# A decoder step on eight cores: six places for the streamed weights, the square chain of the token rows moved ahead, ScalarE empties the last transposes, the first gate and up blocks side by side

## The chip, the cores and the metric

The program runs on the 8 cores of one Trainium2 chip, the same instructions on each core with data of its own. The time of an execution is that of its slowest core, in microseconds of the device. No core waits for another one.

## What is computed

One step of a decoder layer. 2048 prompt tokens are cut into 8 pieces of 256, one for each core; a core also takes one of 8 decoding sequences (4 new tokens, 2048 past ones in 16 pages of a cache). Cut to what matters here:

```python
q, k, v, u, vm = jnp.split(rmsnorm(x, g) @ w_in, ...)          # u, vm through gelu
z = einsum('bqhd,bkhd->bhqk', q, k) * HEAD_DIM ** -0.5 + sb_bias
log_1mb = where(mask, log_sigmoid(-z), 0)
suffix = cumsum(log_1mb, reverse=True) - log_1mb               # stick-breaking
o_sb = einsum('bhqk,bkhd->bqhd', where(mask, exp(log_sigmoid(z) + suffix), 0), v)
o_mlp = u * (causal_spatial_weights @ vm + b_s)                # chunks of 128 tokens
h = x + concatenate([rmsnorm(o_sb, gn_sb), rmsnorm(o_mlp, gn_mlp)]) @ w_out
gate, up = jnp.split(rmsnorm(h, g2) @ w_up, 2)                 # 22 column blocks each
h = h + (gelu(conv3(gate)) * up) @ w_down
h = h + sigmoid(rmsnorm(h, g3) @ w_gate) * (p @ w_proj)
y = rmsnorm(h, g4)
```

D_MODEL is 1024, there are 8 heads of 64, D_FF is 2816, and all is float32. A core needs the keys and values of all tokens before its own, and computes them itself from the tokens, in tiles of 256.

## The kernel before, in words

The instruction streams of the five engines are written out by hand, each in its own function (`sync`, `gpsimd`, `tensor`, `scalar`, `vector`); each engine goes through its stream in order, and semaphores join them. A float32 operand is split into a high part (ScalarE, names ending in `_hi`) and a rest (VectorE, `_lo`), and each product takes three matmuls (`split`, lines L613 to L615). So every weight chunk (128 x 1024, 512 KB) is loaded by SyncE's queue, passed through ScalarE and VectorE, and then read by TensorE.

The stages:

- **Input projection of the core's own tokens.** 20 chunks: four each for K, V, Q, U and VM. K and V chunks stay in `w_hi`, `w_lo` (8 places). The chunks of Q, U and VM pass through four places (`s_land`, `s_hi`, `s_lo`, chunk n in place n % 4). U's chunk c may be loaded when the matmuls of Q's chunk c are done (`q_used`), VM's chunk c when those of U's chunk c are (`u_used`). K begins with `x_land<-x_own` and the first half of chunk 0.
- **Stick-breaking units.** 64 units (tile j of keys, head), n = 8j + head. For unit n TensorE makes the scores (`scores`, L750, L751), ScalarE two sigmoids from them (`rest` L1191, `beta` L1194), VectorE the scan (`rest` L1494), GpSimd the weighing (`weigh`: `beta` L542, `carry` L543). Two units later TensorE transposes the result into bank 3 (`turns(n-2)`, L796), and `turn_out` takes it out: ScalarE the even units (L1200), VectorE the odd ones (L1500). `sums` (L811) multiplies by the values. Between these stand the two halves of a key or value projection of the next tile (`project`). Banks 2 and 7 are shared by small operations in a fixed sequence (`BANK2`, `BANK7`): an operation waits until what stood in the bank before it was read out. For example the transposes of the two tokens before the core's own (`halo_turn`, L827) come at the end of unit 8j + 1; in tile 1 they wait for the square root of the `om` mean (ScalarE L1265), in tile 4 for `few_back`, which VectorE takes out behind its scan and its `turn_out` of unit 33 (L1557).
- **The root of a later tile.** Tile j + 2 needs 1/rms of its 256 tokens. SyncE waits for the values of tile j (`v_ready`), then loads the tokens (`x_land<-x_tiles`, 1 MB) and the first 128 of them as rows (`x_row<-x_rows`, 512 KB). ScalarE squares and sums these rows (`square_rows`, L1104) in the iteration of head 1, which lets the second 128 rows be loaded into the same place, and squares those at head 3. GpSimd takes the root in two parts (`root_of`, L499 to L506), behind the weighing of heads 4 and 5, and TensorE turns it into a row (`root_row`, L640) at head 6.
- **Last tile.** In units 56 to 63 nothing is projected; TensorE runs halves of the output projection (`mlp_half`), VectorE splits their weights (L1385) and adds them to `h` (L1582). Then follow the halves that need the attention's output (`sb_half`), the mean of its squares (L1003), a root (ScalarE L1289), and the feature blocks of `h` one after another: VectorE `x_res` L1666, GpSimd `h` L587, ScalarE `hn_hi` L1296, VectorE `hn_lo` L1653.
- **Feed-forward.** 22 pairs of a gate and an up block; behind the gate block of pair 1 stands the matmul of a mean (L1026) that waits for VectorE's sum L1657. Down projection, embedding gate and final norm follow.

```python
if n >= 1:                                   # turns(n)
    pe.wait_ge(turned_out_dve if (n - 1) % 2 else turned_out_act, (n - 1) // 2 + 1)
```

## Time and profile before

| | us |
|---|---|
| median of three executions | 680.97 |
| lowest, highest | 679.53, 730.69 |
| the profiled execution, its own time | 678.34 |
| its slowest core (0), first to last instruction | 676.8 |
| spans of cores 0 to 7 | 676.8, 670.9, 673.5, 673.5, 672.7, 670.2, 675.9, 670.2 |
| granted TensorE clock of cores 0 to 7 | 0.978, 0.986, 0.989, 0.977, 0.988, 0.983, 0.975, 0.991 |
| busy on core 0: TensorE, VectorE, ScalarE, GpSimd | 629.8, 453.2, 359.8, 244.8 |

The highest of the three is set apart in the comparison. The profiled execution is 2.6 us under the median; what is outside its span is 1.5 us. A granted clock of 1 is 2.4 GHz, and 0.5 is 1.2 GHz. TensorE is busy for 93% of the span: the time is its work, the gaps in it, and the stretches at the lower clock.

### The profile page before, as it was taken

What the parts mean: (1) busy time and instruction counts of PE and PEld (TensorE: products, weight loads), DVE (VectorE), ACT (ScalarE), POOL (GpSimd) and SP (SyncE); (2) the same over time, 40 slices, a digit from 0 to 9 for tenths busy, and PEclk for the clock granted to TensorE, in tenths of its full rate; (3) what the DMA queues carried; (4) which work ended last, traced back from release to release, by engine and by line L of the source; (5) the groups of instructions that cost most, each with busy time, mean ns of one, the idle gap of its engine ahead of it and who ended that gap; (6) DMA issues with size and microseconds to landing.
All of it is one profiled execution on the core that took longest, in us unless ns stands there. A gap on an engine that the chain in (4) does not pass through costs nothing.

```text
span 676.8 us, 14534 instructions; the slowest of 8 cores (670.2 to 676.8 us)
## 1 busy us (share of the span) xinstructions
PE 629.8 (93%) x4709; PEld 558.3 (82%) x4709; DVE 453.2 (67%) x707; ACT 359.8 (53%) x580; POOL 244.8 (36%) x401
## 2 busy tenths in 40 slices
PE   3999799989999989999999888799999999999983
PEld 3889579788787968878788777699999999999983
DVE  3557406858757676685847985599988888455564
ACT  4747335556464553646437652547655557434342
POOL 0101003536538467466724442415544443000001
PEclk9999799989999998999999999899999999999998
DMA  8929502041412515115133300646555655555301
GB/s 216 319 85 219 195 9 88 2 156 47 141 37 79 168 33 187 32 35 184 37 124 125 142 1 2 248 156 178 177 179 185 187 184 175 178 184 186 98 1 64
DMA packets 31168, 85.37 MB, mean 126 GB/s; under 512 B 3944, under 2 KB 12008, under 8 KB 30968
## 3 DMA queue, kind: packets, MB, share of 16 engines
q1 hardware_dynamic: 28536, 76.06, 35.8%
q0 software_dynamic: 2560, 8.39, 4.2%
q8 instruction: 41, 0.67, 0.4%
q14 instruction: 31, 0.25, 0.1%
HBM read 82.24 MB, written 2.20 MB: 125 GB/s over the span
## 4 chain that ended last, share of the span: by engine, by line
PE 78%; DVE 7%; issue 4%; DMA 4%; POOL 3%; ACT 2%; SPq 1%; DVEq 0%; ACTq 0%; POOLq 0%
PE bank L613 21%; PE bank L614 20%; PE bank L615 20%; PE bank L811 4%; PE bank L796 3%; PE bank L750 3%; PE bank L751 2%; DVE rest L1494 2%; DMA s_land<-weights 2%; DVE b_lo L1385 1%; DMA x_row<-x_rows 1%; DMA x_land<-x_own 1%; POOL pages L546 1%; POOL beta L542 1%; PE bank L640 1%
## 5 line engine op out<-in xcount | busy, mean ns | idle before, releaser
L1494 DVE TENSOR_TENSOR_SCAN rest<-rest 128x256 f32<-128x256 f32 x128 | 90.7, 749 | 49.8 <-ACT rest L1191 47.2
L613 PE MATMUL bank<-hn_hi,b_hi 128*128 128x264 f32 x416 | 120.6, 290 | 3.4 <-DVE hn_lo L1653 1.6
L542 POOL TENSOR_TENSOR beta<-beta,rest 128x512 f32<-128x512 f32 x64 | 75.2, 1175 | 130.4 <-DVE rest L1494 129.6
L615 PE MATMUL bank<-hn_hi,b_lo 128*128 128x264 f32 x416 | 119.1, 286 | 0.0
L614 PE MATMUL bank<-hn_lo,b_hi 128*128 128x264 f32 x416 | 119.0, 286 | 0.0
L1385 DVE TENSOR_TENSOR b_lo<-b_land,b_hi 128x1024 fp32r<-128x1024 f32 x84 | 102.8, 1243 | 13.6 <-ACT b_hi L1093 13.6
L1191 ACT ACTIVATE rest<-bank,minus_bias 128x512 f32<-128x512 f32 x64 | 44.0, 688 | 90.7 <-PE bank L751 74.2
L613 PE MATMUL bank<-x_hi,w_hi 128*128 128x256 f32 (+1 forms) x256 | 76.3, 298 | 11.8 <-DVE w_lo L1379 11.8
L1093 ACT ACTIVATE b_hi<-b_land 128x1024 fp32r<-128x1024 f32 x84 | 83.9, 1046 | 0.0
L613 PEld LDWEIGHTS bank<-hn_hi,b_hi 128*128 128x128 f32 x416 | 79.4, 191 | 5.2 <-issue 5.1
L614 PEld LDWEIGHTS bank<-hn_lo,b_hi 128*128 128x128 f32 x416 | 79.6, 191 | 0.1
L615 PEld LDWEIGHTS bank<-hn_hi,b_lo 128*128 128x128 f32 x416 | 79.2, 190 | 0.0
L614 PE MATMUL bank<-x_lo,w_hi 128*128 128x256 f32 (+1 forms) x256 | 73.4, 287 | 0.0
L615 PE MATMUL bank<-x_hi,w_lo 128*128 128x256 f32 (+1 forms) x256 | 73.3, 286 | 0.0
L613 PEld LDWEIGHTS bank<-x_hi,w_hi 128*128 128x128 f32 x256 | 49.9, 195 | 11.8 <-issue 11.8
L613 PE MATMUL bank<-w_hi,x_hi 128*128 128x512 f32 x136 | 56.5, 416 | 0.0
L615 PE MATMUL bank<-w_hi,x_lo 128*128 128x512 f32 x136 | 53.7, 395 | 0.0
L614 PE MATMUL bank<-w_lo,x_hi 128*128 128x512 f32 x136 | 53.6, 394 | 0.0
L614 PE MATMUL bank<-f_lo,b_hi 128*128 128x262 f32 x176 | 50.0, 284 | 0.0
L613 PE MATMUL bank<-f_hi,b_hi 128*128 128x262 f32 x176 | 49.9, 283 | 0.0
L614 PEld LDWEIGHTS bank<-x_lo,w_hi 128*128 128x128 f32 x256 | 49.8, 195 | 0.0
L615 PE MATMUL bank<-f_hi,b_lo 128*128 128x262 f32 x176 | 49.8, 283 | 0.0
(246 smaller groups left out, 1531.9 us busy)
## 6 DMA issues: line engine op xcount, KB each, us to landing
b_land<-weights SPq DMA_DIRECT2D x84, 512.0 KB, 4.6
x_row<-x_rows SPq DMA_DIRECT2D x16, 512.0 KB, 6.7
x_land<-x_tiles SPq DMA_DIRECT2D x7, 1024.0 KB, 5.7
s_land<-weights SPq DMA_DIRECT2D x12, 512.0 KB, 9.9
w_land<-weights SPq DMA_DIRECT2D x7, 512.0 KB, 10.9
x_land<-x_own SPq DMA_DIRECT2D x4, 264.0 KB, 8.8
x_res<-x_own SPq DMA_DIRECT2D x1, 1056.0 KB, 5.1
y_out<-y_sb SPq DMA_DIRECT2D x1, 528.0 KB, 2.7
```

Source lines behind the costliest of these rows:

```text
L542: nc.gpsimd.tensor_tensor(beta[n % 3][:, :, :], beta[n % 3][:, :, :], rest[n % 3][:, :, 1:TILE + 1], ALU.mult).then_inc(weighed, 1)
L613: nc.tensor.matmul(out, stat_hi, mov_hi, start=first, stop=False)
L614: nc.tensor.matmul(out, stat_hi, mov_lo, start=False, stop=False)
L615: return nc.tensor.matmul(out, stat_lo, mov_hi, start=False, stop=last)
L750: nc.tensor.matmul(out, q_hi[:, p, e, tokens], held, start=True, stop=False)
L751: last = nc.tensor.matmul(out, q_lo[:, p, e, tokens], held, start=False, stop=j > 0)
L796: last = nc.tensor.transpose(bank[3][:, kb * TILE + i * P:kb * TILE + (i + 1) * P], beta[n % 3][:, i, kb * P:(kb + 1) * P], ident[:, :])
L811: last = nc.tensor.matmul(bank[4][HD * e:HD * e + HD, 0:TILE], v[j % 2][:, kb, (2 * p + e) * HD:(2 * p + e + 1) * HD], aT[(2 * q + e) % 3] ...
L1093: nc.scalar.activation(split_of(n)[0][:, :], land_of(n)[:, :], ACT.Copy).then_inc(b_hi_done, 1)
L1191: nc.scalar.activation(rest[n % 3][:, :, 0:TILE], z, ACT.Sigmoid, bias=minus_bias[:, head:head + 1], scale=-1.0).then_inc(rest_out, 1)
L1385: nc.vector.tensor_tensor(lo[:, :], land_of(n)[:, :], f32(hi[:, :]), ALU.subtract).then_inc(b_lo_done, 1)
L1494: nc.vector.tensor_tensor_scan(back, back, back, rest[n % 3][:, i, TILE:TILE + 1], ALU.mult, ALU.min).then_inc(scanned, 1)
```

## The change

- **Streamed weights.** Q's first two chunks get two more places (`r_q`), so U's first two chunks find theirs free and are loaded with no wait, before the rows of group 4; U2 and U3 wait for Q2 and Q3, VM's chunks for U's as before. The spatial weights wait for three VM chunks instead of one. The first instruction of ScalarE is a copy into `scratch`; the first load is that of the tokens.
- **Roots.** ScalarE squares the rows at heads 0 and 2 instead of 1 and 3 and takes the tokens' high parts at heads 2 and 4; VectorE's `low_x` and `low_keys` move to heads 4 to 6. GpSimd takes both parts of the root ahead of the weighing.
- **Last tile.** ScalarE takes out all transposes of units 56 to 63. TensorE runs `mlp_half` ahead of `turns`. After unit 63 block 4 is started first.
- **Feed-forward.** The last output block goes to bank 7 (wait: `sb_root`) instead of bank 5; the banks of gate and up are renamed. The first gate block and the first up block are interleaved feature by feature. The matmul L1026 waits for all of `out_scaled`.

```diff
-    stream_at = [r_p, r_p + 2 * KB, r_ks + 2 * KB, r_u]
+    stream_at = [r_p, r_p + 2 * KB, r_ks + 2 * KB, r_u, r_q, r_q + 2 * KB]
...
+    STREAM = (4, 5, 0, 1, 2, 3, 0, 1, 2, 3, 0, 1)
...
+    def q_or_u_used(n):
+
+        if n < U0:
+            return (q_used, n - Q0 + 1) if n < U0 - 1 else (q_ready, 4)
+        return (u_used, n - U0 + 1) if n < VM0 - 1 else ready("u3")
...
-    OUT_BANK = (5, 6, 0, 1, 2, 3, 4, 5)
-    PROJ_BANK = [7] + [(JF - 4 + mt) % 4 for mt in range(4)]
+    OUT_BANK = (5, 6, 0, 1, 2, 3, 4, 7)
+
+    MAIN, UP = (5, 6, 2, 3), (0, 1, 4)
+    PROJ_BANK = [7] + [MAIN[(JF - 4 + mt) % 4] for mt in range(4)]
...
+    def turned_out(n):
+
+        last_tile = UNITS - HEADS
+        if n >= last_tile:
+            return turned_out_act, last_tile // 2 + n - last_tile + 1
+        return (turned_out_dve if n % 2 else turned_out_act), n // 2 + 1
...
+            sp.dma_start(x_land[0][:, 0:2, :], x_own[:, 0:2, :]).then_inc(x_own_landed[0], 16)
             sp.dma_start(cols[:, :], columns).then_inc(cols_loaded, 16)
             sp.dma_start(w_land[0][:, 0:BANK], weights[0, :, 0:BANK]).then_inc(k0_landed, 16)
-            sp.dma_start(x_land[0][:, 0:2, :], x_own[:, 0:2, :]).then_inc(x_own_landed[0], 16)
...
-            sp.wait_ge(vm_used, 1)
+            sp.wait_ge(vm_used, 3)
...
                     carry_in(n + 1)
+                if n % 8 in (4, 5) and n // 8 + 2 < TILES:
+                    root_of(n // 8 + 2, n % 8 - 4)
                 weigh(n)
...
-                        pe.wait_ge(out_scaled, 1)
+                        pe.wait_ge(sb_root, 1)
...
                 if n < UNITS - HEADS:
                     project(j + 1, head, 0)
-                if 2 <= n < UNITS + 2:
+                elif n < UNITS:
+                    mlp_half(head)
+                if 2 <= n < UNITS:
                     turns(n - 2)
...
+            act.wait_ge(filled, 1)
+            nc.scalar.activation(scratch[:, :], half_power[:, 0:1], ACT.Copy)
...
                 if j + 2 < TILES:
-                    if head == 1:
-                        square_rows(groups_of(j + 2)[0])
-                    if head in (2, 3):
-                        high_x(j + 2, head - 2)
-                    if head == 3:
-                        square_rows(groups_of(j + 2)[0] + 1)
+                    if head in (0, 2):
+                        square_rows(groups_of(j + 2)[0] + head // 2)
+                    if head in (2, 4):
+                        high_x(j + 2, head // 2 - 1)
...
-                if n >= 2 and n % 2 == 1:
+                if n % 2 == 1 and 0 <= n - 2 < UNITS - HEADS:
                     turn_out(n - 2)
...
-                    if head == 5:
+                    if head == 4:
                         low_keys(j + 1, slice(0, 2))
                     if head == 6:
+                        low_keys(j + 1, slice(2, 4))
                         halo_scan(j + 1)
-                    if head == 7:
-                        low_keys(j + 1, slice(2, 4))
```

ScalarE in units 8 and 9 (tile 1, heads 0 and 1), where `x_row7` is the first half of the rows of tile 3. Before:

```order
L1191 ACTIVATE rest2_150<-bank0,minus_bias_47 128x2x256 [waits z_ready,carried]
L1194 ACTIVATE beta2_153<-bank0,consts_sb_46 128x512 [waits turned]
L1200 ACTIVATE aT0_154<-bank3 128x512 [waits turned,o_ready]
L1191 ACTIVATE rest0_148<-bank1,minus_bias_47 128x2x256 [waits z_ready,carried]
L1194 ACTIVATE beta0_151<-bank1,consts_sb_46 128x512 [waits turned]
L1104 ACTIVATE x_row7_122,square_sum_52<-x_row7_122 128x1024 [waits x_row_loaded3,filled]
L1265 ACTIVATE rs_58<-bank7,eps_48 128x264 [waits bank7_ready,om_summed]
L1221 ACTIVATE halo_aT_65<-bank7 128x256 [waits bank7_ready]
```

Now:

```order
L1224 ACTIVATE rest2_157<-bank0,minus_bias_47 128x2x256 [waits z_ready,carried]
L1227 ACTIVATE beta2_160<-bank0,consts_sb_46 128x512 [waits turned]
L1233 ACTIVATE aT0_161<-bank3 128x512 [waits turned,o_ready]
L1134 ACTIVATE x_row7_129,square_sum_52<-x_row7_129 128x1024 [waits x_row_loaded3,filled]
L1224 ACTIVATE rest0_155<-bank1,minus_bias_47 128x2x256 [waits z_ready,carried]
L1227 ACTIVATE beta0_158<-bank1,consts_sb_46 128x512 [waits turned]
L1296 ACTIVATE rs_59<-bank7,eps_48 128x264 [waits bank7_ready,om_summed]
L1254 ACTIVATE halo_aT_66<-bank7 128x256 [waits bank7_ready]
```

The square with its wait for the rows' load stood behind the sigmoids of unit 9 and stands now ahead of them.

GpSimd in units 36 and 37 (tile 4), where the root of tile 6 is taken. Before:

```order
L499 TENSOR_SCALAR mean_square_53<-square_sum_52 128x2 [waits x_squared]
L500 TENSOR_TENSOR guess_55<-mean_square_53,half_power_54 128x2 [waits x_step]
L501 TENSOR_TENSOR guess_sq_56<-guess_55 128x2 [waits x_step]
L537 COPY rest2_150<-carry_60 128x2 [waits x_step,carried]
L542 TENSOR_TENSOR beta1_152<-beta1_152,rest1_149 128x512 [waits scanned,z_out]
L543 COPY carry_60<-rest1_149 128x2
L503 TENSOR_TENSOR guess_55<-guess_55,consts_sb_46 128x2
L504 TENSOR_TENSOR guess_sq_56<-guess_sq_56,mean_square_53 128x2
L505 TENSOR_SCALAR guess_sq_56<-guess_sq_56 128x2 [waits x_step]
L506 TENSOR_TENSOR rs_cols_57<-guess_55,guess_sq_56 128x2 [waits x_step]
```

Now:

```order
L521 TENSOR_SCALAR mean_square_53<-square_sum_52 128x2 [waits x_squared]
L522 TENSOR_TENSOR guess_55<-mean_square_53,half_power_54 128x2 [waits x_step]
L523 TENSOR_TENSOR guess_sq_56<-guess_55 128x2 [waits x_step]
L561 TENSOR_TENSOR beta0_158<-beta0_158,rest0_155 128x512 [waits x_step,scanned,z_out]
L562 COPY carry_61<-rest0_155 128x2
L556 COPY rest2_157<-carry_61 128x2 [waits carried]
L525 TENSOR_TENSOR guess_55<-guess_55,consts_sb_46 128x2
L526 TENSOR_TENSOR guess_sq_56<-guess_sq_56,mean_square_53 128x2
L527 TENSOR_SCALAR guess_sq_56<-guess_sq_56 128x2 [waits x_step]
L528 TENSOR_TENSOR rs_cols_57<-guess_55,guess_sq_56 128x2 [waits x_step]
```

Both parts stood one weighing (L542) later; the second no longer waits behind the scan of its unit.

TensorE where the feed-forward begins. Before:

```order
L613 MATMUL bank0<-hn_hi_201,b_hi8_173 128x264 [waits b_lo_done,out_scaled,hn_lo_done]
L614 MATMUL bank0<-hn_lo_202,b_hi8_173 128x264
L615 MATMUL bank0<-hn_hi_201,b_lo8_183 128x264
L613 MATMUL bank0<-hn_hi_201,b_hi8_173 128x264 [waits hn_lo_done]
L614 MATMUL bank0<-hn_lo_202,b_hi8_173 128x264
```

Now:

```order
L632 MATMUL bank5<-hn_hi_208,b_hi8_180 128x264 [waits b_lo_done,hn_lo_done,out_scaled]
L633 MATMUL bank5<-hn_lo_209,b_hi8_180 128x264
L634 MATMUL bank5<-hn_hi_208,b_lo8_190 128x264
L632 MATMUL bank0<-hn_hi_208,b_hi9_181 128x264 [waits out_scaled]
L633 MATMUL bank0<-hn_lo_209,b_hi9_181 128x264
L634 MATMUL bank0<-hn_hi_208,b_lo9_191 128x264
```

Each feature block of `hn` is now used by gate (`b_hi8`) and up (`b_hi9`) before the next is waited for.

## Rows read from the trace of the kernel before

**Rows 1.** What TensorE waited for, core 0, whole span: total, times, longest

```profile
PE bank L796 <- DVE aT L1500: 6.0, 5, 2.0
PE bank L613 <- DVE s_lo L1379: 5.0, 2, 4.1
PE bank L640 <- POOL rs_cols L506: 3.8, 3, 2.2
PE bank L827 <- ACT rs L1265: 2.1, 1, 2.1
PE bank L613 <- DVE x_res L1666: 2.1, 1, 2.1
PE bank L613 <- DVE h L1582: 1.3, 1, 1.3
```

**Rows 2.** Chain of waits, the start and VM's first chunk: start, length

```profile
1.97 6.21 DMA x_land<-x_own
59.80 10.55 DMA s_land<-weights
```

**Rows 3.** ScalarE's timeline, the start: start, length, idle before in brackets

```profile
8.25 1.28 ACT L1133 ACT_TABLE_LOAD   x1 [8.25 <-DMA x_land<-x_own]
13.39 1.33 ACT L1088 ACTIVATE w_hi<-w_land,cols 128x512 fp32r<-128x512 f32 x2 [1.11 <-DMA w_land<-weights]
```

**Rows 4.** Stages: length, busy time and count per engine, granted clock, DMA share, GB/s

```profile
70.00:77.20 7.20, 4.83 (x12) 3.19 (x13) 4.59 (x9) 5.19 (x10) 0.00 (x0) 0.53 0.61 245
387.50:391.50 4.00, 4.00 (x34) 3.54 (x34) 3.19 (x4) 1.55 (x2) 2.32 (x4) 0.57 0.02 4
```

**Rows 5.** GpSimd's timeline, units 28 and 29: start, length, idle before

```profile
242.01 1.86 POOL L542 TENSOR_TENSOR beta<-beta,rest 128x512 f32<-128x512 f32 x1 [3.56 <-DVE rest L1494]
244.12 1.18 POOL L499 TENSOR_SCALAR mean_square<-square_sum 128x2 f32<-128x2 f32 x1
246.32 0.23 POOL L501 TENSOR_TENSOR guess_sq<-guess 128x2 f32<-128x2 f32 x1
```

**Rows 6.** ScalarE's timeline, units 8 and 9

```profile
138.90 0.60 ACT L1200 ACTIVATE aT<-bank 128x512 f32<-128x512 f32 x1 [0.50 <-PE bank L796]
142.46 0.69 ACT L1191 ACTIVATE rest<-bank,minus_bias 128x512 f32<-128x512 f32 x1 [2.96 <-PE bank L751]
144.52 1.06 ACT L1104 ACTIVATE x_row<-x_row 128x1024 f32<-128x1024 f32 x1 [0.79 <-DMA x_row<-x_rows]
145.69 1.28 ACT L1265 ACT_TABLE_LOAD   x1
```

**Rows 7.** ScalarE and VectorE timelines, unit 33, and TensorE's transposes behind it

```profile
268.43 1.06 ACT L1104 ACTIVATE x_row<-x_row 128x1024 f32<-128x1024 f32 x1 [0.22 <-DMA x_row<-x_rows]
267.81 1.39 DVE L1494 TENSOR_TENSOR_SCAN rest<-rest 128x256 f32<-128x256 f32 x2 [0.74 <-ACT rest L1191]
269.12 0.66 DVE L1500 COPY aT<-bank 128x512 f32<-128x512 f32 x1
269.70 0.15 DVE L1557 COPY few_scale<-bank 128x1 f32<-128x1 f32 x1
270.15 0.41 PE L827 MATMUL bank<-ident_sb,halo_b 128*128 128x128 f32 x2
```

**Rows 8.** Squares of tiles 2 to 5 (170 to 330 us): core 0, then core 4; last numbers: idle before

```profile
L1104 ACT ACTIVATE x_row<-x_row 128x1024 f32<-128x1024 f32 x8 | 8.4, 1053 | 3.6 <-DMA x_row<-x_rows 3.6
L1104 ACT ACTIVATE x_row<-x_row 128x1024 f32<-128x1024 f32 x8 | 8.4, 1052 | 13.2 <-DMA x_row<-x_rows 13.2
```

**Rows 9.** Units 56 to 63 on core 0, stage view

```profile
377.90:409.90 32.00, 27.25 (x213) 23.40 (x212) 28.98 (x44) 19.28 (x32) 15.88 (x23) 0.95 0.21 76
```

**Rows 10.** VectorE and TensorE timelines, first pairs of the feed-forward

```profile
440.57 4.23 DVE L1657 TENSOR_REDUCE rs<-sq 128x264 f32<-128x2112 f32 x1
444.73 3.48 DVE L1385 TENSOR_TENSOR b_lo<-b_land,b_hi 128x1024 fp32r<-128x1024 f32 x3
446.95 0.48 PE L613 MATMUL bank<-hn_hi,b_hi 128*128 128x264 f32 x1
```

More of the change, by code:

```diff
@@ L243, in build_program @@
     w_landed = [sem(f"w_landed{n}") for n in range(8)]
-    s_landed = [sem(f"s_landed{n}") for n in range(4)]
+    s_landed = [sem(f"s_landed{n}") for n in range(6)]
     x_own_landed = [sem(f"x_own_landed{n}") for n in range(4)]
@@ L308, in at_slot, with slot_of @@
         return next((name for name, s in slots.items() if s == slot), None)
+    STREAM = (4, 5, 0, 1, 2, 3, 0, 1, 2, 3, 0, 1)
+    def slot_of(n):
+        return STREAM[n - Q0]
     def own_loads(n):
-        return sum(m % 4 == n % 4 for m in range(Q0, n + 1))
+        return sum(slot_of(m) == slot_of(n) for m in range(Q0, n + 1))
+    def q_or_u_used(n):
+        if n < U0:
+            return (q_used, n - Q0 + 1) if n < U0 - 1 else (q_ready, 4)
+        return (u_used, n - U0 + 1) if n < VM0 - 1 else ready("u3")
     def b_landed(n):
@@ L375, in load_w @@
                 elif n < OUT0:
-                    if U0 <= n < VM0:
-                        sp.wait_ge(*((q_used, n - U0 + 1) if n < U0 + 3 else (q_ready, 4)))
-                    elif n >= VM0:
-                        sp.wait_ge(*((u_used, n - VM0 + 1) if n < VM0 + 3 else ready("u3")))
-                    sp.dma_start(land_of(n)[:, :], weights[n]).then_inc(s_landed[n % 4], 16)
+                    earlier = [m for m in range(Q0, n) if slot_of(m) == slot_of(n)]
+                    if earlier:
+                        sp.wait_ge(*q_or_u_used(earlier[-1]))
+                    sp.dma_start(land_of(n)[:, :], weights[n]).then_inc(s_landed[slot_of(n)], 16)
                 else:
@@ L414, in _ @@
             sp.dma_start(x_land[1][:, :, 0:TILE], x_tiles[0]).then_inc(x_landed[1], 16)
-            load_w(U0)
             load_rows(3)
+            for c in range(2):
+                load_w(U0 + c)
             load_rows(4)
-            for c in range(1, 4):
+            for c in range(2, 4):
                 load_w(U0 + c)
@@ L978, in _ @@
                     project(j + 1, head, 1)
-                elif n < UNITS:
-                    mlp_half(head)
                 if n < 4:
@@ L985, in _ @@
                 if n == UNITS:
+                    turns(n - 2)
+                    sb_half(4, (0,))
                     sb_half(0, (0,))
@@ L988, in _ @@
                 if n == UNITS + 1:
-                    sb_half(0, (1,))
-                    sb_half(1, (1,))
-                    for mt in range(2, 5):
-                        sb_half(mt, (0, 1))
+                    sb_half(2, (0, 1))
+                    for mt in (4, 0, 1):
+                        sb_half(mt, (1,))
+                    turns(n - 2)
+                    sb_half(3, (0, 1))
                 if n >= 4 and n % 2 == 0:
@@ L1044, in _ @@
                 if mt < 4:
-                    pe.wait_ge(proj_out, max(m for m in range(KD) if PROJ_BANK[m] == mt) + 1)
+                    pe.wait_ge(proj_out, max(m for m in range(KD) if PROJ_BANK[m] == MAIN[mt]) + 1)
                 else:
@@ L1052, in _ @@
                         pe.wait_ge(f_lo_done, k + 1)
-                    last = split(bank[mt % 4][:, HALO:N], *block_of(DOWN0 + lin // 8, lin % 8), f_hi[:, k, HALO:N], f_lo[:, k, HALO:N], k == 0, k == JF - 1)
+                    last = split(bank[MAIN[mt % 4]][:, HALO:N], *block_of(DOWN0 + lin // 8, lin % 8), f_hi[:, k, HALO:N], f_lo[:, k, HALO:N], k == 0, k == JF - 1)
                     if lin % 8 == 7:
@@ L1064, in _ @@
                         pe.wait_ge(hn_lo_done, KD + k + 1)
-                    last = split(bank[mt % 4][:, 0:N], *block_of(GATE0 + mt, k), hn_hi[:, k, :], hn_lo[:, k, :], k == 0, k == KD - 1)
+                    last = split(bank[MAIN[mt % 4]][:, 0:N], *block_of(GATE0 + mt, k), hn_hi[:, k, :], hn_lo[:, k, :], k == 0, k == KD - 1)
                 last.then_inc(ple_ready, 1)
@@ L1243, in _ @@
                     sigmoids(n)
-                if n >= 2 and n % 2 == 0:
+                if n >= 2 and (n % 2 == 0 or n - 2 >= UNITS - HEADS):
                     turn_out(n - 2)
@@ L1681, in gate_in @@
                     dve.wait_ge(rows_kept, j - 2)
-                g, z = gate_t[j % 3], bank[j % 4]
+                g, z = gate_t[j % 3], bank[MAIN[j % 4]]
                 nc.vector.tensor_tensor(g[:, 0:DEC0 - STATE], z[:, 0:DEC0 - STATE], rs[:, 0:DEC0 - STATE], ALU.mult).then_inc(gate_out, 1)
```

77 lines of the change are left out of this document (40 added, 37 removed).

## The prediction

> **What bounds the kernel now.** The span is TensorE's: the engine table gives it 629.8 of 676.8 us, and the chain that ended last runs through its matmuls. What an edit can win is then of two kinds, gaps of TensorE and stretches at 1.2 GHz. So I read first the waits of TensorE alone [rows 1], then for each wait the chain or the timeline around it to see what ends last there [rows 2, 3, 5 to 7], then the granted clock behind the gaps [rows 4], and last the same waits on other cores [rows 8], since the metric is the slowest of eight. The reader should see that the waits of [rows 1] belong to five places: VM's first weights (5.0), the root row (3.8), the square root of the om mean (2.1), the last tile (6.0 and 1.3) and the last output block (2.1). Before them stands the start, 11.8 us until the first matmul, with one table load in it.
>
> **Start.** On core 0 the tokens land at 8.19 [rows 2], the table load of 1.28 follows [rows 3], and TensorE starts at 11.8. With the tokens first in the queue and the table loaded early, the first half of K's chunk is the later one; if the two merely change places it lands at about 8.2, and high part, rest and matmul follow at 9.8. But the next chunk bounds it: its high part starts at 13.39 after a DMA wait [rows 3], and the rest is made 1.6 us later, at 14.96, at the same time as before, because the bytes ahead of it are the same. In the old run TensorE came to it at 16.4. So the gain is 1.5, not 2.0 plus 1.3. Bounds: 0.3 (cores whose first load came early wait for this chunk already) to 2.0. In a sentence by itself: the Trainium skill (ScalarE: Activation LUTs, "What ACT_TABLE_LOAD costs") counts a switch at about 2.66 us, load and drain together; the row shows 1.28 and the next activation at its end, so by the page the start would gain at most 1.4 more, which the second chunk takes back anyway.
>
> **Six places for the weights.** VM's first chunk is issued at 59.80 and lands 10.55 later [rows 2]. Its issue waits for U's first chunk to be used, before and after: the six places free U0 and U1, not VM0. What they move is about 1 MB of U and a row load out of the 10 us ahead of the stores of keys and values, behind which VM0 stands in the queue. Of the 1.5 MB in that backlog some 0.6 MB are still open when the stores are issued; at the 245 GB/s of the stage from 70.0 [rows 4] that is 2.4 us, and the stores themselves stay. I take 1.7 off the 5.0 of [rows 1], of which 0.9 is U's last chunk. Bounds: 0 (the stores alone set the landing) and 5.0 (all of it). Behind this gap 6.8 us ran at 1.2 GHz (granted 0.53 over 7.2 us [rows 4]), of which 4.8 us were TensorE's work, so 2.4 lost; with a gap of 3.3 instead of 4.1 I take 1.5 of that back, between 0 and 2.4. The wait for three VM chunks instead of one puts the spatial weights some 12 us later; VM's matmuls end at 97.6 and the mixing begins at 101, the load takes 4.2 and the mask 1.1 behind about 92, so 97.3 and a cover of 3.7 us: nothing. If the load took 8 us, the excess would be paid in full.
>
> **Root chain ahead of the weighing.** The waits L640 <- L506 are 3.8 in three [rows 1]. The second part of the chain stood behind a weighing that waits for the scan; now it doesn't. The first part costs GpSimd from 244.12 to 246.55, 2.4 us [rows 5], ahead of a weighing before which it idled 3.56 [rows 5], so that the weighing isn't late, and TensorE needs it only two units on. All 3.8 go. The longest of them, 2.2, was followed by 3.4 us at 1.2 GHz, another 1.7 (a stretch like the last of [rows 4]: 0.57 over 4 us, half of the time lost).
>
> **What pays for it: the squares at head 0.** SyncE issues the rows' load behind the tokens' load, and both behind `v_ready` of the tile; that is not moved. The rows of tile 3 land at 144.4, when ScalarE idles for them at head 1 already [rows 6]. ScalarE is free for the square at 139.5 now [rows 6] and stands until 144.4, with the sigmoids of unit 9 queued behind (ready at 142.46) [rows 6]. So in each of tiles 1 to 5 the sigmoids of head 1 come a square (1.15 us) behind the landing. Who waits for that:
> - Tile 1: the sigmoids (1.38) now stand between the square and the table load of the om root [rows 6], and the transposes L827 wait for that root. The 2.1 of [rows 1] become 3.4: +1.3.
> - Tiles 2 to 5: VectorE's scan of head 1 (1.4) and behind it its `turn_out` (0.66) end at landing + 4.1, counting square, first sigmoid, scan and copy. TensorE wants bank 3 for the next transposes 9.9 us after the tile's first sigmoid (tile 2 of the timeline: 179.2 and 189.1). The old square came 6.0 after that sigmoid plus its idle time, so the stall is this idle time plus 0.1. On core 0 the idle is 3.6 in these four tiles [rows 8]: +3.7 to 4.0.
> - Tile 4: worse, since `few_back` is taken out by VectorE behind the same scan and copy, at 269.70 in the old run, and L827 waits for it already at 270.15 [rows 7]. Now the square ends at 269.6, then sigmoid 0.7, scan 1.4, copy 0.6, `few_scale`: 272.5. That is 2.5 instead of the 0.3 counted above: +2.2.
>
> Together +7.3 on core 0, against 3.8 + 1.7 gained. On core 4 the idle is 13.2 [rows 8], and the same sum is 1.3 + 13.2 + 2.2 = 16.7. A price from below: with no idle at all in the rows it is still 1.3 + 2.2. I see no exclusion of this: nothing hides ScalarE's wait, as the slack of the units is the two units between weighing and transposes, and the copies out of bank 3 have only one.
>
> In sentences by themselves: the Trainium skill (DMA: Bandwidth & Descriptors, "Issuing engines are not separate DMA queues") says that the DMAs of all issuing engines share the same 16 engines and interleave. GpSimd's page loads run beside these row loads, and by that rule the rows would land no earlier for a page issued from another engine; the idle of 3.6 on one core and 13.2 on another in [rows 8] agrees with a shared resource.
>
> **Last tile.** TensorE stands 7.3 us in it (6.0 for VectorE's copies, 1.3 for `h`) [rows 1], while VectorE is busy 29.0 of 32.0 us [rows 9]: VectorE bounds this stage at 3.6 us a unit. Without its four copies (4 x 0.66 = 2.6) it comes to 3.3, and TensorE's own work there (27.3 less the slow clock's share) to 3.2. ScalarE with 19.3 busy takes 2.4 more. Followed unit by unit, one wait of 1.1 stays at unit 56 (VectorE's two `low_keys` and the halo scan are now in a row), 0.8 before the transposes of unit 62 and 0.9 for the last half of `h`, so 2.8 to 3.7 of the 7.3 remain: -3.6, and -1.7 for the slow 3.4 us at 387.8 [rows 4]. Bounds: 2.6 (VectorE's saved time alone) and 7.3.
>
> **Feed-forward.** Bank 7 instead of bank 5 removes the 2.1 of [rows 1], but what is late next is `hn_lo`, from the same VectorE chain. Interleaving takes the first up block (24 matmuls, 2.9 us) into the gaps between blocks. But VectorE's sum ends at 444.8 and the next weights' rests at 446.0 [rows 10], and pair 1's up block, which started at 446.95 [rows 10], needs them: 0.9 at most on core 0, 0 on cores that ran this stretch at 2.4 GHz. I take -0.9.
>
> **The sum.** Core 0: -1.5 -1.7 -1.5 -3.8 -1.7 -3.6 -1.7 -0.9 = -16.4, and +7.3: 676.8 to 667.7. Core 4, with a span of 672.7: -1.5 -1.7 -0.8 -3.8 -3.6 -1.7 -0.4 = -13.5 (half the slow stretch at VM, none at the root), and +16.7: 675.9. There the stalls are 4 to 6 us long, and gaps of 2 us had a slow stretch behind them on some cores: +1.7 for one, so 677.6. A late landing need not fall on the same core again, but with 8 cores and four tiles some core has it; I take 676 for the slowest span. Outside the span 1.5: 677.5 against 678.34 of the profiled execution, the same within 0.1%. The median shown is 2.6 above that execution; I leave the forecast at 677.5 and put the difference into the range.
>
> **Rivals.**
> 1. *The squares' wait is absorbed.* If the copies out of bank 3 and `few_back` are not last in these units, or the rows land sooner, only the removed gaps count: core 0 at 660, and the slowest then those with few slow stretches to lose, such as core 6 (675.9 less some 9 for gaps and 3 for clock). 664 to 670. For it: TensorE never waits for a sigmoid in the old trace. Against: L827 had 0.3 us to spare behind VectorE's few_scale [rows 7].
> 2. *The stall grows on the slowest core.* Mechanism: a late row load at head 0 stops the chain sigmoid, scan, copy, and the gap is followed by a slow stretch each time. Place: tiles 3 to 5. Price: core 4's 16.7 plus 1.7 for each of four such stalls, 23.5 against 13.5 removed, on top of a core as long as core 0: 683 to 688. It decides from an idle of some 10 us in the four tiles on the core that is also hit at VM; 13.2 speaks for it, and that this core had the better clock against it.
> 3. *The weights' places do nothing* because the stores set VM0's landing: 1.7 and 1.5 less gained, 680. That the last tile's copies fit ScalarE is sure, so no rival stands on it.
>
> **How the numbers follow.** Forecast (674 to 682, with rival 3 in it) 0.53; rival 1 0.32; rival 2 0.15. The likeliest is the first: 677.5. For the range I leave out the lower fifth of rival 1's cases and what is above rival 2: 666 to 687. A measurement of this kernel tells a change from none at about 2%, 13.6 us. Faster by more than that needs under 667.4, half of rival 1 at most: 0.13. Slower needs over 694.6, more than rival 2's price: 0.03. Within: 0.84.
>
> **What the profile of the changed kernel would show.** Right: L1134 (squares) idle for its DMA over 5 us in each of tiles 1 to 5, L815 or L846's transposes waiting for a VectorE copy in tiles 3 to 5, the halo transposes of unit 33 waiting about 2.5 for `few_scale`, no wait of the root row, 2.8 to 3.7 us of waits in the last tile, VM0's landing about 1.7 earlier against the end of U, and pair 1's up block held by `b_lo`. Wrong: the first matmul of VM less than 1 us behind U (then all of 5.0 is gained), or squares that idle but leave TensorE without a wait. A late start of `ws` beyond 101 would make the sum wrong the other way.

## The result and the profile after

The changed kernel takes 688.12 us, median of four (685.55, 686.11, 690.13 and 724.08); the kernel before takes 680.40. The ratio is 1.0104, with a 95% interval of 1.0064 to 1.0144: slower by about 1%, small but outside its own uncertainty. The forecast was 677.5 in a range of 666 to 687: the median lies 1.1 above the range, the profiled execution inside it. In the profiled execution (685.55) the cores span 680.0, 675.7, 677.4, 673.2, 684.0, 678.1, 676.9 and 679.5.

In some executions of either kernel two or four cores run at a granted clock of 0.81 to 0.95 and take longer, so ratios leave such executions out, and the mean span in the table of experiments, which is over the cores with a granted clock above 0.96 alone, is all that is read where it says "none". For the kernel before this mean span is 673.3, 673.8 and 673.8 on the three chips of the experiments, for the changed one 677.9, measured apart from them.

First the waits of TensorE after, core 0 (total, times, longest), those that bear on the change:

```profile
PE bank L632 <- DVE w_lo L1410: 10.7, 3, 7.9
PE bank L815 <- DVE aT L1531: 8.6, 8, 2.3
PE bank L632 <- DVE s_lo L1410: 5.6, 1, 5.6
PE bank L632 <- DVE hn_lo L1683: 3.2, 1, 3.2
PE bank L846 <- DVE few_scale L1588: 2.2, 1, 2.2
PE bank L846 <- ACT rs L1296: 1.9, 1, 1.9
PE bank L632 <- DVE h L1613: 1.3, 1, 1.3
```

and on core 4, now the slowest:

```profile
PE bank L815 <- DVE aT L1531: 9.0, 8, 3.2
PE bank L632 <- DVE s_lo L1410: 7.4, 1, 7.4
PE bank L846 <- DVE few_scale L1588: 2.6, 1, 2.6
PE bank L846 <- ACT rs L1296: 2.2, 1, 2.2
```

Against [rows 1]: the root row (3.8) and the last output block's `x_res` (2.1) are gone. The wait ahead of VM (5.0 in two) is not smaller but larger. The copies out of bank 3 by VectorE (6.0 in five, nearly all in the last tile) cost 8.6 in eight, now in the middle tiles. A `few_scale` wait is new.

TensorE's time by stage, mean of the eight cores of each profiled execution, from the start of VectorE's scans and of the first blocks of each kind:

| stage | before | after |
|---|---|---|
| to the first matmul | 10.5 | 7.9 |
| to Q's first matmul (that included) | 42.4 | 42.3 |
| on to unit 0 | 57.0 | 57.3 |
| units 0 to 7 | 38.5 | 37.9 |
| units 8 to 55 | 240.8 | 249.1 |
| unit 56 to the feed-forward | 50.0 | 47.5 |
| feed-forward to the end | 244.2 | 244.0 |
| span | 673.0 | 678.1 |

**The start.** TensorE begins 2.6 us earlier, and of this 0.1 is left at Q. TensorE and ScalarE on core 0:

```profile
7.86 0.56 PE L632 MATMUL bank<-x_hi,w_hi 128*128 128x264 f32 x1 [7.86 <-DVE w_lo L1410]
14.29 1.33 ACT L1118 ACTIVATE w_hi<-w_land,cols 128x512 fp32r<-128x512 f32 x2 [0.57 <-DMA w_land<-weights]
16.01 0.56 PE L632 MATMUL bank<-x_hi,w_hi 128*128 128x264 f32 x1 [2.51 <-DVE w_lo L1410]
```

The stage view of the same core after (length, busy time with count for TensorE, weight loads, VectorE, ScalarE and GpSimd, granted clock, DMA share, GB/s):

```profile
8.00:12.00 4.00, 3.69 (x16) 3.41 (x17) 0.75 (x1) 0.73 (x1) 0.00 (x0) 1.00 0.94 246
16.00:19.40 3.40, 3.39 (x15) 3.40 (x16) 3.40 (x6) 3.27 (x6) 0.00 (x0) 0.50 1.03 353
```

and one stretch of before:

```profile
12.00:14.00 2.00, 2.00 (x10) 2.00 (x11) 1.03 (x2) 0.89 (x2) 0.00 (x0) 1.00 1.01 276
```

The two halves of K's first chunk are used up at 13.2; TensorE stands 2.51 us for the second chunk, and behind this runs 3.4 us at 1.2 GHz. The first matmuls, too, are slow in both kernels: 16 in 3.7 us after and 10 in 2.0 before is the pace of the stretch at granted 0.50 (15 in 3.4), although the clock column shows 1.00 there. They start 0.22 us apart until 15.7 before and until 12.6 after, and 0.12 apart then.

**VM's first chunk.** The chain on core 4, SyncE's last two stores (values, decoding values) and the load that TensorE waits for (start, length), then the same load before on that core:

```profile
55.80 1.53 SPq L446
57.41 0.31 SPq L448
57.81 13.06 DMA s_land<-weights
```

```profile
59.42 10.18 DMA s_land<-weights
```

The load is issued 1.6 earlier and lands at 70.87 instead of 69.60. The stage view says what the DMA engines did meanwhile, and what came behind it:

```profile
58.00:66.00 8.00, 7.53 (x63) 7.32 (x61) 6.78 (x10) 3.47 (x5) 0.22 (x1) 1.00 1.21 91
68.70:78.90 10.20, 6.01 (x14) 4.16 (x15) 5.89 (x11) 6.60 (x12) 0.00 (x0) 0.50 0.55 218
```

The DMA engines are busy throughout (1.21: the packets' times, added up, exceed the engines' time) and move 91 GB/s, with the stores of keys and values in flight; and then come 10.2 us at 1.2 GHz. On core 0 it is 1.13 and 151 GB/s in the same 8 us. TensorE's waits for streamed weights (`s_lo`) vary from run to run. Their mean over the eight cores is 5.2 and 4.4 in the two profiles with four places (the kernel before and the one with squares at head 0) and 5.9, 4.5, 4.3 and 4.1 in the four with six places, all with the stores ahead: on the mean the six places changed nothing.

**The middle tiles.** Squares of tiles 2 to 5, core 0 and core 4 (last numbers: ScalarE idle before them), to be read beside [rows 8]:

```profile
L1134 ACT ACTIVATE x_row<-x_row 128x1024 f32<-128x1024 f32 x8 | 8.4, 1055 | 20.7 <-DMA x_row<-x_rows 20.7
L1134 ACT ACTIVATE x_row<-x_row 128x1024 f32<-128x1024 f32 x8 | 8.4, 1054 | 21.8 <-DMA x_row<-x_rows 21.8
```

One of them on core 4, tile 3, followed through ScalarE, VectorE and TensorE:

```profile
230.79 1.06 ACT L1134 ACTIVATE x_row<-x_row 128x1024 f32<-128x1024 f32 x1 [6.99 <-DMA x_row<-x_rows]
231.85 0.67 ACT L1224 ACTIVATE rest<-bank,minus_bias 128x512 f32<-128x512 f32 x1
232.69 1.39 DVE L1525 TENSOR_TENSOR_SCAN rest<-rest 128x256 f32<-128x256 f32 x2 [6.26 <-ACT rest L1224]
234.00 0.67 DVE L1531 COPY aT<-bank 128x512 f32<-128x512 f32 x1
234.81 0.63 PE L815 MATMUL bank<-ident_sb,beta 128*128 128x128 f32 x4 [3.23 <-DVE aT L1531]
```

ScalarE waits 6.99 for the rows. The sigmoid, the scan and the copy follow without a pause, and TensorE's transposes have waited 3.23 when the copy is done. 3.4 us at 1.2 GHz follow, from 236.0 on:

```profile
236.00:239.40 3.40, 3.40 (x30) 2.38 (x30) 0.57 (x1) 2.17 (x4) 1.37 (x4) 0.50 0.02 5
```

That is the chain of the prediction.

### The profile page after: what moved, and what is told of

Same layout as the page of the kernel before. It is cut to its first block, busy times and chain, and to the rows that moved or that the text cites. A ratio compares the mean times of both kernels' runs of the same rounds, so it can differ in the third digit from the quotient of the medians.

```text
span 684.0 us, 14524 instructions; the slowest of 8 cores (673.2 to 684.0 us)
## 1 busy us (share of the span) xinstructions
PE 631.2 (92%) x4709; PEld 559.3 (82%) x4709; DVE 454.0 (66%) x703; ACT 361.0 (53%) x585; POOL 249.7 (37%) x401
## 4 chain that ended last, share of the span: by engine, by line
PE 74%; DVE 7%; DMA 6%; issue 5%; ACT 4%; POOL 3%; SPq 1%; DVEq 0%; ACTq 0%; POOLq 0%
PE bank L632 19%; PE bank L633 19%; PE bank L634 19%; PE bank L830 4%; PE bank L815 3%; PE bank L769 3%; DMA x_row<-x_rows 2%; DMA s_land<-weights 2%; PE bank L770 2%; DVE rest L1525 1%; DVE b_lo L1416 1%; DMA w_land<-weights 1%; POOL pages L565 1%; DVE rs L1691 1%; DVE aT L1531 1%
## 5 line engine op out<-in xcount | busy, mean ns | idle before, releaser
L1525 DVE TENSOR_TENSOR_SCAN rest<-rest 128x256 f32<-128x256 f32 x128 | 98.7, 812 | 62.9 <-ACT rest L1224 57.9
L561 POOL TENSOR_TENSOR beta<-beta,rest 128x512 f32<-128x512 f32 x64 | 77.0, 1203 | 134.5 <-DVE rest L1525 128.5
L634 PEld LDWEIGHTS bank<-x_hi,w_lo 128*128 128x128 f32 x256 | 50.7, 198 | 0.0
L632 PE MATMUL bank<-f_hi,b_hi 128*128 128x262 f32 x176 | 49.9, 283 | 0.0
```

Source lines behind the costliest of these rows:

```text
L561: nc.gpsimd.tensor_tensor(beta[n % 3][:, :, :], beta[n % 3][:, :, :], rest[n % 3][:, :, 1:TILE + 1], ALU.mult).then_inc(weighed, 1)
L632: nc.tensor.matmul(out, stat_hi, mov_hi, start=first, stop=False)
L634: return nc.tensor.matmul(out, stat_lo, mov_hi, start=False, stop=last)
L1525: nc.vector.tensor_tensor_scan(back, back, back, rest[n % 3][:, i, TILE:TILE + 1], ALU.mult, ALU.min).then_inc(scanned, 1)
```

## The experiments

| run | median us | ratio to before (95%) | mean span |
|---|---|---|---|
| changed kernel | 688.12 | 1.010 (1.006 to 1.014) | 677.9 |
| rows a tile earlier | 667.99 | 0.984 (0.982 to 0.987) | 663.3 |
| squares back | 669.93 | 0.987 (0.984 to 0.990) | 664.2 |
| stores behind VM's loads | 676.31 | 0.998 (0.995 to 1.001) | 669.6 |
| start back | 683.29 | 1.007 (1.004 to 1.009) | 675.2 |
| both repairs | 661.67 | 0.969 (0.957 to 0.981) | 657.8 |
| both, start back | 678.23 | none | 658.8 |
| before, stores behind | 685.82 | none | 668.1 |
| before, squares at head 0 | 704.28 | none | 683.4 |
| both, four places | 663.82 | 0.978 (0.976 to 0.980) | 659.5 |
| rows earlier, key stores behind | 663.28 | 0.977 (0.975 to 0.980) | 658.4 |
| both, last tile back | 664.38 | 0.979 (0.977 to 0.981) | 660.5 |
| both, low_keys back | 660.03 | 0.972 (0.970 to 0.974) | 655.4 |

The runs come from three chips: rows two to five of the table from one, the next four from another, the last four from a third. Where a difference is taken between chips, the kernel before says how far they agree: within 0.5 on the mean span. The ratio of "both repairs" rests on two executions of the kernel before, one of them 10 us longer than the other; by the mean spans it is 0.976. For "less than the changed kernel" one thing more: from Q to unit 0 its profile has 57.3, but 55.4, 55.8 and 55.4 stand in the three runs that leave that stage's cause alone (rows a tile earlier, squares back, start back). So up to 1.9 of each such difference can be the spread of that wait.

**Rows a tile earlier**

```diff
                 else:
+                    load_rows(groups_of(t)[0])
                     sp.wait_ge(v_ready, 2 * (t - 2) + 2)
                 sp.dma_start(x_land[t % 2][:, :, 0:TILE], x_tiles[t - 1])...
-                if t > 2:
-                    load_rows(groups_of(t)[0])
                 load_rows(groups_of(t)[0] + 1)
```

> The changed kernel, with the first of each tile's two row loads issued ahead of the wait for the tile's V and of the tokens' load, instead of behind both (tiles 3 and later; the place in x_row is free a tile earlier). Squares stay at heads 0 and 2. Theory A (the wait of the square at head 0 for its rows is what the tiles lose, 8 us on core 0 and 13 on core 4 between units 8 and 48): the square's idle of 3.4 to 7.3 in tiles 2 to 5 goes to under 1, the transposes' stalls behind it go, and the time falls by 7 to 12 us, to 676 to 681 against the changed kernel's 688. Tile 1 keeps its wait, since its order is not touched. Theory B (the tiles lose to the other things that moved with it, GpSimd's root chain ahead of a weighing and VectorE's low_keys and low_x at other heads): the square's idle goes, the stalls of the transposes stay, and the time stays within 2 us of 688.

Measured: 2.6% less than the changed kernel, some 17 us at the slowest core and 14.6 on the mean of the cores. The same squares on core 4:

```profile
L1133 ACT ACTIVATE x_row<-x_row 128x1024 f32<-128x1024 f32 x8 | 8.4, 1050 | 0.0
```

No idle; the stalls behind the squares are gone, and so are the waits for `few_scale` and the om root. Of the copies of bank 3 waits of 0.4, 1.1 and 0.7 stay. Units 8 to 55 take 236.5 on the mean, 12.6 less than after and 4.3 less than before. Theory B is out. It was more than the 7 to 12 expected. One reason is in the edit: it also moves the rows of tile 3, which are squared in tile 1, so tile 1 did not keep its wait as expected. The om root's wait (1.6 to 2.7 on the eight cores of the changed kernel) went too, and with it the stretch at 1.2 GHz that six of them had behind it. The slowest core gains more than the mean: with the rows' landing in play the slowest of eight was 7.6 above the mean span, without it 3.6.

**Squares back**

```diff
-                    if head in (0, 2):
-                        square_rows(groups_of(j + 2)[0] + head // 2)
                     if head in (2, 4):
                         high_x(j + 2, head // 2 - 1)
+                    if head in (1, 3):
+                        square_rows(groups_of(j + 2)[0] + head // 2)
```

> The changed kernel with the squares back at heads 1 and 3; high_x stays at heads 2 and 4, GpSimd's root chain stays ahead of the weighing. Theory A: the stalls behind head 0 go, 7 to 12 us less than the changed kernel, 676 to 681; the root chain then has its second sum of squares later, so of the 3.8 us of root row waits up to 2 may come back. Theory B: within 2 us of 688.

Measured: 13.7 less on the mean, Theory A and more than its 7 to 12, with units 8 to 55 in 237.9, 11.2 less. No wait for the root row came back, so the root chain's place ahead of the weighing does its work without the earlier squares.

**Stores behind VM's loads**

```diff
+            for c in range(4):
+                load_w(VM0 + c)
+            load_rows(5)
             sp.wait_ge(k_out, 4)
...
-            for c in range(4):
-                load_w(VM0 + c)
-            load_rows(5)
```

> The changed kernel with the loads of VM's four chunks and of row group 5 issued ahead of the stores of keys and values. Theory A (the stores set VM's landing: from 58 to 66 the DMA engines are busy all the time and move only 79 to 109 GB/s; VM0 is issued earlier than before and lands no earlier): VM0 lands within 4 us of its issue, at about 61, the wait of 5 to 7 us ahead of VM and the stretch at 1.2 GHz behind it go, and the time falls by 5 to 9 us, to 679 to 683. Theory B (the DMA engines are slow there for all, as the other cores' traffic and the row loads crowd them): VM0 still takes 8 us or more from issue to landing and the time falls by less than 2 us. A cost that may come: the stores run later and delay the tokens of tile 2 or the spatial weights; then a gap appears at the mixing, near 97.

Measured: 8.3 less on the mean, Theory A. From Q to unit 0 the cores take 50.2 instead of 57.3, and the wait ahead of VM is 0.9 on the mean. On the same core 4 the two stretches of above read

```profile
58.00:66.00 8.00, 7.50 (x62) 7.29 (x61) 7.68 (x12) 6.16 (x8) 0.21 (x1) 1.00 0.60 193
68.70:78.90 10.20, 10.20 (x48) 7.33 (x47) 3.78 (x7) 3.61 (x7) 0.00 (x0) 1.00 0.62 202
```

193 GB/s instead of 91 at half the DMA share, and 48 matmuls at full clock where there were 14. VM's first load lands 3.6 after its issue.

**Start back** (and the first load of `x_land` again behind those of `cols` and of `w_land`'s first half)

```diff
-            act.wait_ge(filled, 1)
-            nc.scalar.activation(scratch[:, :], half_power[:, 0:1], ACT.Copy)
```

> The changed kernel with the start undone: the columns and the first half of K's chunk ahead of the tokens again, and no early table load. Theory A (the start gains nothing, since what comes first at the second K chunk is bound by the bytes ahead of it, and TensorE's earlier start turns into waits there of 0.3 to 3 us, on cores 0 and 7 with 3.4 us at 1.2 GHz behind): the first matmul moves back to 9.3 to 11.9 and the waits at K's chunks go; the time stays within 1 us of 688. Theory B (the start gained its 1.5 to 2 and the loss is elsewhere): 1.5 to 2 us slower, 690.

Measured: the first matmul is back at 10.5 on the mean, and Q begins at 42.6 against 42.3. The stage shows nothing either way. The whole was 2.7 less, more than Theory A allows. In the profile 1.9 of it lie between Q and unit 0 (55.4 against 57.3), the stage that varies by as much in runs which leave the start alone, and units 8 to 55 take 248.8 against 249.1. So the 2.7 can't be put down to the start.

**Both repairs, and both with the start back**

> The changed kernel with both repairs: the first row load of a tile issued a tile earlier, and VM's loads issued ahead of the stores of keys and values. Theory A (the two losses lie in different stages and add up): 17.6 and 8.3 us less than the changed kernel, so 0.972 of the kernel before, 659 to 663. Theory B (one takes part of the other's gain, since with the stores later, at 66 to 78, the tokens of tile 2 or the spatial weights come later): over 665, with a new wait between 90 and 140.

> As the run with both repairs, and the start undone (columns and K's first half ahead of the tokens, no early table load). Theory A (the early start turns into waits at K's second and third chunk with a stretch at 1.2 GHz on some cores): 1 to 3 us less than with both repairs alone. Theory B (the start gains 1.5 once the rest no longer waits for the stores): 1 to 2 us more.

Measured: 657.8 mean span, 20.1 less than the changed kernel. The two repairs add up nearly: alone they gave 14.6 and 8.3, on top of each other 11.8 and 5.5. With the start back it is 658.8, so the early start is worth 1.0 or nothing here. Since the sign differs from the run above, the start is only shown to be worth no more than some 2 us either way.

**Before with stores behind, and before with squares at heads 0 and 2**

> The kernel before with one edit: VM's loads and row group 5 ahead of the stores of keys and values. Four places for the weights as before. Theory A (the stores alone made the wait of 5.0 ahead of VM): that wait falls below 1.5 and the slow stretch behind it goes, 5 to 8 us less than before, ratio 0.988 to 0.993; then six places are not needed for it. Theory B (with four places the bytes of U and of the rows are in the way too, so the six places are half of the repair): 1 to 3 us less, VM's first chunk still 7 us or more from issue to landing.

> The kernel before with one edit: the squares of a tile's rows at heads 0 and 2 instead of 1 and 3. Root chain behind the weighing, low_keys and low_x where they were. Theory A (the wait of the square at head 0 stops sigmoid, scan and copy, whatever else moved): the square's idle grows to 3.4 and more per tile, TensorE waits 0.7 to 3.5 for the copies in each of tiles 2 to 5, and the time grows by 8 to 14 us, less what of the 3.8 of root row waits goes by the earlier squares; 686 to 691, ratio 1.010 to 1.020. Theory B (the stalls need VectorE's low_keys at head 4 or the root chain's new place as well): within 2 us of before.

Measured for the stores: 668.1, that is 5.7 less than before from this one move, with four places. The waits of core 4:

```profile
PE bank L796 <- DVE aT L1500: 6.0, 5, 2.0
PE bank L640 <- POOL rs_cols L506: 3.9, 3, 2.2
PE bank L613 <- DVE s_lo L1379: 2.8, 2, 1.5
```

VM's wait is 1.5 (1.3 for U's last chunk stand beside it); all others are those of [rows 1]. For the squares: 683.4, 9.6 more than before, from this edit alone. Core 6:

```profile
PE bank L796 <- DVE aT L1498: 10.1, 8, 2.5
PE bank L827 <- DVE few_scale L1555: 5.5, 1, 5.5
PE bank L827 <- ACT rs L1263: 4.7, 1, 4.7
PE bank L640 <- POOL rs_cols L506: 3.5, 3, 2.2
```

The three kinds of stall (copies, `few_scale`, om root) are there without the moved low_keys and root chain, and the root row still waits 3.5: earlier squares do not help it. Both runs came out as their Theory A.

**Four places again, on top of both repairs**

```diff
-    STREAM = (4, 5, 0, 1, 2, 3, 0, 1, 2, 3, 0, 1)
+    STREAM = (0, 1, 2, 3, 0, 1, 2, 3, 0, 1, 2, 3)
```

> As the run with both repairs (rows a tile earlier, VM's loads ahead of the stores; its undisturbed cores had a mean span of 657.8), but with four places for the weights of Q, U and VM instead of six. Theory A (the six places bring nothing of their own: VM's first load is issued when U's first chunk is used, with four or with six, and its landing was set by the stores): mean span 657 to 659. Theory B (U's first chunks, loaded 20 us earlier, keep their bytes out of VM's way): 2 to 4 us more, a wait of over 2 us ahead of U or VM.

Measured: 1.7 more, between the theories. Waits of 0.75 ahead of U's last and 1.54 ahead of VM's first chunk stand on core 4, where six places leave 0.86. From Q to unit 0 the cores take 51.5 instead of 50.2. So six places are worth 1 to 2 us, once the stores are out of the way.

**Only the keys' stores behind**

> The changed kernel with rows a tile earlier and of the stores only the two of the keys (512 KB in pieces of 1 KB and 8 KB in pieces of 16 bytes) behind VM's loads; those of the values (pieces of 4 KB) stay ahead. In the records of the changed kernel the keys' 1 KB pieces take 144 ns each and the 16 byte ones 42 ns, 95 us of the DMA engines' time in all, 5.9 us on each of 16. Theory A (the keys' small pieces are what holds VM's load up): VM0 lands within 5 us of its issue, the wait ahead of VM is 0.7 to 1.5, mean span 657 to 659 as with both repairs. Theory B (any store of half a megabyte ahead of it costs its share): a wait of 2 to 4 stays, mean span 660 to 663.

Measured: 658.4 against 657.8 with all stores behind. VM's first load takes 6.9 from issue to landing on core 4 (3.5 with both repairs) and TensorE waits 1.4 there, 0.8 on core 6. So the keys' stores (pieces of 1 KB and of 16 bytes) made nearly all of the lost time; the equal bytes of the values (4 KB pieces) still hold the load up, but cost the kernel 0.6, on another chip. The Trainium skill (DMA: Bandwidth & Descriptors, "Queues, rings and completion order") says that each DMA engine takes the descriptors of a ring in order; the trace agrees, as VM's load on core 4 landed 13.06 after its issue behind the stores and 3.6 ahead of them. The Trainium skill (the same page, "Specifications") asks for at least 512 bytes per transfer for the full rate. In this trace that was not enough: the 1 KB pieces, above that bound, took 144 ns each on core 4, and the 4 KB pieces around them, with four times the bytes, 250; behind the loads, with both repairs, the 1 KB pieces took 46. In all the 1 KB pieces took 74 us of engine time and the 16 byte ones 21.

**Last tile back, and low_keys back, both on top of both repairs**

In the first, TensorE's `turns` and `mlp_half` are in the old order, so are the output blocks, and VectorE takes out its half in units 56 to 63 again:

```diff
-        if n >= last_tile:
-            return turned_out_act, last_tile // 2 + n - last_tile + 1
...
-                if n >= 2 and (n % 2 == 0 or n - 2 >= UNITS - HEADS):
+                if n >= 2 and n % 2 == 0:
```

In the second:

```diff
-                    if head == 4:
+                    if head == 5:
                         low_keys(j + 1, slice(0, 2))
                     if head == 6:
-                        low_keys(j + 1, slice(2, 4))
                         halo_scan(j + 1)
+                    if head == 7:
+                        low_keys(j + 1, slice(2, 4))
```

> As the run with both repairs, with the last tile undone: VectorE takes out its half of the transposes, the halves of the feed-forward matmuls stand behind the transposes, the output blocks in the old order (banks, and the first gate and up block together, stay as changed). Forecast theory (the last tile brings 3.6 of waits, and 1.7 on cores that had the stretch at 1.2 GHz): mean span 4 to 5 us more than 657.8, the waits of VectorE's copies back at 6.0 or so. Theory B (what the two traces show from unit 48 to the first feed-forward block, 2.7 us on the mean of the cores, because what comes next at the output blocks eats half): 2 to 3.5 us more.

> As the run with both repairs, with VectorE's low_keys back at heads 5 and 7 (4 and 6 in the changed kernel). Theory A (the waits of 0.4 at unit 8, 1.1 at unit 32 and 0.7 at unit 53, all for a VectorE copy of transposes, that are new in the changed kernel and stayed in every repaired one, are the price of low_keys at heads 4 and 6, where they stand with low_x in one unit): those waits go, mean span 1.5 to 2.5 us less, 655 to 656. Theory B (they belong to the later copies out of bank 7 and would come anyway): within 0.7 us of 657.8.

Measured: the last tile undone costs 2.7, Theory B; unit 56 to the feed-forward takes 49.9 instead of 47.3. VectorE's copies wait 7.8 in all on core 4 instead of 2.7, 5.1 more where 6.0 had been expected. With low_keys back it is 2.4 less, Theory A: units 8 to 55 take 233.5 instead of 236.7, while units 0 to 7 take 0.9 more. At 660.03 (0.972, 0.970 to 0.974) this is the fastest of all, 3% below the kernel before. Core 4:

```profile
PE bank L631 <- DVE hn_lo L1683: 3.2, 1, 3.2
PE bank L631 <- DVE h L1612: 2.0, 2, 1.3
PE bank L814 <- POOL beta L560: 1.0, 1, 1.0
PE bank L631 <- DVE s_lo L1409: 0.7, 1, 0.7
```

No wait for a VectorE copy of the transposes is left on this core.

## Why the prediction was wrong

The sum for core 4 was 672.7 - 13.5 + 16.7 + 1.7 = 677.6, and that core spans 684.0. Compared by stage of core 4, forecast and measured change: up to unit 0 -4.0 and +2.3; units 0 to 7 nothing and -0.6; units 8 to 55 +14.6 (16.7 and 1.7 less the root row's 3.8) and +12.7; from unit 56 on -5.7 and -3.1. On core 0, forecast at 667.7 and measured at 680.0: -4.7 and +0.7; nothing and -0.6; +1.8 and +8.0; -6.2 and -5.1. The rest of the way to the median is that 676 was taken where the sum had 677.6, and that the median lies 2.6 above the profiled execution.

**"I take 1.7 off the 5.0" of VM, and 0.8 to 1.5 of clock: this step failed**, and with the start it makes 6.3 of the 6.4 us of core 4. The forecast priced 0.6 MB of the backlog at 245 GB/s and let the stores "stay". But the stores did not merely stay: in these 8 us they held the DMA engines of core 4 at 91 GB/s, and VM's load, issued 1.6 earlier, landed 1.3 later. TensorE, arriving earlier, turned it all into waiting (7.4) and the wait into 10.2 us at 1.2 GHz. The change of sign on core 4 is that of one profile; what all the profiles with the stores ahead show is that the wait with six places is on the mean what it was with four. The lower bound of the term, 0, was the right value on the mean, and rival 3 named the cause. It carried no weight of its own, and no bound lay below zero for a longer slow stretch. The move of the stores alone gives 5.7 before and 8.3 after.

**The start's 1.5: failed.** It was right that a later K chunk bounds it. It was wrong to count the time until then as gain: the first matmuls run at half pace wherever they begin (3.9 us long before, 4.7 after on core 0), the second chunk's high part started at 14.29 on core 0 and not at 13.39, and the wait there had 3.4 us at 1.2 GHz behind it on cores 0 and 7. Measured at Q: 0.1 earlier on the mean, 1.1 later on core 0.

**The root row: right.** Its 3.8 are gone on all cores, and with the squares alone moved 3.5 of it stays, so it is the root chain's move that did it.

**The squares at head 0: right as a mechanism, with the clock left out on one core and the stalls too long on the other.** The stall, by the forecast, is the square's start less 6.0, both counted from the tile's first sigmoid, and so it was within 0.4: squares at 9.2, 8.2 and 7.3 gave stalls of 3.2, 2.2 and 1.4. But the landings were taken from one trace, core by core. Core 0's came mostly later than there, core 4's mostly sooner: 6.6 to 9.4 into the tile on the eight cores, against 6.2 to 8.2 on core 0 before and 6.8 to 10.2 on core 4. In the forecast's own terms, over what the tiles waited before, core 0 lost 7.8 us to stalls where 7.3 had been expected, and core 4 9.0 where 16.7 had been. Behind these stalls stood two new stretches of 3.4 us at 1.2 GHz on core 0 and three on core 4; the forecast had none and one. At its own 1.7 for each that is an estimated 3.4 and 5.1 us. Against the run with the rows a tile earlier, units 8 to 55 took 14.3 more on core 0 (251.0 against 236.7) and 15.8 on core 4, and that includes the om root's old wait of 2.1 and 2.2. The om root's wait itself did not grow as forecast: 1.9 and 2.2, where 3.4 had been expected; with the stores behind it was 3.1 on core 4, with the squares alone moved 2.1 to 4.7 on the eight. `few_scale` waited 2.2 to 3.0 on the eight cores, 2.5 forecast. In tiles 4 and 5 core 0's load is issued at the same point as before (0.1 ahead of the first sigmoid), so it is the transfer that took longer there; why, no run settles.

**A term that was missing:** VectorE's low_keys at heads 4 and 6 were costed at nothing in the middle tiles. They made the waits of 0.4, 1.1 and 0.7, worth 2.4 with what follows.

**The last tile: waits right, gain too large on most cores.** 3.2 of 7.3 us remain on core 0 (2.8 to 3.7 forecast), and from unit 56 to the feed-forward it gained 5.0 of a forecast 5.3. The mean gained 2.6. Before, five cores (0, 1, 4, 5 and 7) had a stretch at 1.2 GHz behind the first copies; after, six have one between 410 and 424, at a wait of 2.1 for `h` that is 1.3 on the two without it, 0 and 7. Core 4 before and after:

```profile
383.50:386.90 3.40, 3.40 (x26) 3.13 (x28) 2.85 (x4) 1.54 (x2) 1.72 (x4) 0.50 0.04 12
420.30:423.70 3.40, 3.40 (x17) 2.91 (x14) 0.42 (x1) 0.00 (x0) 0.00 (x0) 0.50 0.00 0
```

So only cores 0 and 7 kept the 1.7 of clock, and cores 2, 3 and 6 paid it anew. And with the wait in the tile gone, 3.2 for `hn_lo` stand in front of the feed-forward where 2.1, 0.8 and a few parts of 0.3 were. The feed-forward gained 0.2, the low end of the 0.9 taken for the interleaved gate and up blocks; no run undoes this part by itself.

**Rivals.** Rival 2's time (683 to 688) came to within 0.2, but not by its price: the gap and slow stretch it named did follow one another, yet cost core 4 some 14 us, not 23.5. The loss at VM put it there. Rival 1 is refuted by the stalls.

## What to carry to other kernels

Here the stores ahead of a load in its queue, and the size of their pieces, set when it landed, not its own issue time: put the loads that the tensor engine needs next ahead of stores that nobody waits for, and look at GB/s beside the DMA share before adding buffers. When an in-order engine is given a step earlier, move the transfer that feeds it earlier as well, or everything queued behind it inherits the transfer's landing. Judge by the slowest of the cores: a wait on a landing that varies cost it 3 to 4 us more than the mean here. And when a gap is priced, price the stretch at 1.2 GHz behind it too, on every core.

## What was not expected of the hardware

The keys' store of 512 KB in pieces of 1 KB took 74 us of DMA engine time (144 ns a piece) when it ran ahead of VM's loads (core 4 of the changed kernel), and 24 us (46 ns) when it ran behind them, from 72 on (core 0 with both repairs). TensorE's first matmuls, 0.22 us apart for 3.2 to 7.1 us, run at half pace while the granted clock in the profile reads 1.00. With the tokens first and the table loaded early, the first matmul comes 2.6 earlier and Q's 0.1 earlier.
